# Prompt attention of a hybrid decoder step: two buffers of short probabilities, output rows between the two row maxima, and short transposes ahead of the wide ones where the head pair changes

## The chip, the cores and the metric

One core of a Trainium2 chip runs the kernel. The metric is device time in microseconds, the median of several executions; less is better. All times below are microseconds unless marked ns.

## The reference, cut to what matters

One decoder layer is computed for a prompt of 1024 tokens and for 8 sequences of 8 sampled tokens. The part that the change touches is the causal attention of the prompt: 8 heads, keys and queries of 96 numbers (64 + 32 rotary), values of 64.

```python
sc = attn_scores(qn, qp, k_nope, k_pe)            # 128 queries against 1024 keys
sc = jnp.where(kpos[None, :] <= qpos[:, None], sc, NEG_INF)
p = jax.nn.softmax(sc, axis=-1)
o = jnp.einsum("bhqk,bkhd->bqhd", p.astype(v.dtype), v)
```

Before it come the norms, the input projection and the convolution's inputs; after it the attention of the sampled tokens over 128 cached pages, the output projection, the feed-forward part and the per-layer input.

## The kernel before, in words

Every engine has its own instruction list, written by hand, and the lists meet in semaphores. An engine runs its list in order, so an instruction that waits holds up all behind it.

Prompt attention works on two heads (a head pair c, 0 to 3) at a time. A pair has 8 tiles of 128 queries and two heads, 16 units. They are run as 8 steps (TILES = 8), and STEPS = 32 steps k = 0 to 31 cover the four pairs. Each step holds one **short** unit (g = 0, query tile i = s // 2, so 1, 1, 2, 2, 3, 3, 4, 4 blocks of 128 keys for s = k % 8) and one **wide** unit (g = 1, tile 7 - s // 2, so 8, 8, 7, 7, 6, 6, 5, 5 blocks). `unit_of` (L513) gives this, `seq_of` the place of a unit in the order of the scores.

A unit goes through these stages:

- `scores(g, k)` (PE, L2822 to L2844): query times keys into PSUM, three products per 512 columns for pairs 1 to 3, the plain product for pair 0, and one product that adds the causal mask. Short scores have one bank (4), wide ones two pairs of banks (0-1, 2-3). So short scores of step k wait for the exponential of step k-1 (`prob_ready`, L2827), wide ones for that of step k-2.
- `row_max(g, k)` (DVE, L1979): the negated maximum of each row.
- `expo(g, k)` (ACT, L1366 to L1373): the exponential, from PSUM into a probability tile in SBUF, with the row sum; a second instruction reads the sum out. Wide tiles have two buffers (named arena and glu_s in the trace), short ones one, `prob_s`. `expo` waits until PE has transposed what the buffer held: `pt_done` at `turned(g, k - 1 - g)`, which is the step before for short units and two steps before for wide ones.
- `short_T(k)` and `wide_T(k)` (PE, L2868 and L2855): transposes of the probability blocks into PSUM, short ones to bank 7, wide ones to banks 5 and 6.
- Copies of the transposes to SBUF: `wide_copy` (DVE, L1995; the first four blocks of a wide unit), `long_copy` (ACT, L1382; the rest), and for short units `short_dve` (DVE, L2000) on even steps or `short_act` (ACT, L1387) on odd ones. The next `short_T` and `wide_T` wait for these copies, since their banks are single.

At a pair's last step `pair_end(c)` (PE) multiplies the probabilities by the values (`weigh`, L2882): query tiles 0 to 3 first (needs all short copies), then tiles 4 to 7 in two halves (needs the last wide and long copies). `out_copy(n)` (ACT, L1377) moves a result to `oT`, `out_T(n)` (PE, L2892) transposes it into bank 7, and `out_rows(n)` (DVE, L1986 and L1987) multiplies it by the reciprocal sums and counts `o_evac`. `out_T(2c)` stands between the two halves of the wide weighing; `out_T(2c + 1)` is issued one step later, after the first scores of the next pair.

The lists around the change, for step k:

- PE (L2916 on): scores(0, k+1), scores(1, k+2), at a pair's first step out_T of the pair before, then short_T(k) and wide_T(k); at a pair's first step (k % 8 == 0) wide_T(k) comes first. Its short_T waits for `o_evac` of 2c, since out_T used the same bank 7.
- ACT (L1401 on): long_copy(k-1), at a pair's first step out_copy, up to six `high_qk` (rounded copies of later queries and keys, L1364) and out_copy, then expo(0, k+1), short_act(k) on odd steps, expo(1, k+2), and in pair 0 one high_qk.
- DVE (L2005 on): wide_copy(k-1), at a pair's first step four convolution taps (`taps`, L1793, work for another stage) and out_rows of the pair before, row_max(0, k+1), row_max(1, k+2), at a pair's first step the second out_rows, and short_dve(k) on even steps. After the last step four taps and the last two out_rows.
- POOL: low parts of queries and keys (`low_qk`, L1073), behind ACT's high_qk. SP loads the first cached pages once certain scores are done.

Of the kernel before, what the change touches and what calls it, by code (L numbers as in the profile page):

```python
# [18 lines left out]
P = 128  # L19
# [17 lines left out]
TILES = SEQ // P  # L37
# [24 lines left out]
STEPS = TILES * NH // 2  # L62
# [49 lines left out]
F32 = mybir.dt.float32  # L112
# [35 lines left out]
def build(nc, A, O):  # L148
    ctx = ExitStack()
    with ctx:  # L150
        ctx.enter_context(nc.allow_non_contiguous_dma("weights by slices, gains broadcast"))
        def sb(name, shape, dt=F32):
            return ctx.enter_context(nc.sbuf_tensor(name, shape, dt))

        def sem(name):
            return ctx.enter_context(nc.semaphore(name))
# [26 lines left out]
        causal = sb("causal", [P, P])  # L183
        self_mask = sb("self_mask", [NS, NS])
        inv_n = sb("inv_n", [P, 3 + 3 * NH])
        with nc.sbuf_tensor("prob_s", [P, 512], F32) as prob_s:
            pass
        g_q = sb("g_q", [P, QL])
        g_kv = sb("g_kv", [P, KL])
# [186 lines left out]
        prob = [R.take(SEQ), glu_s[:, :, :, :].rearrange("p a b c -> p (a b c)")[:, 0:SEQ]]  # L376
# [124 lines left out]
        def s_(name):  # L501
            if name not in S:
                S[name] = sem(name)
            return S[name]
# [8 lines left out]
        def unit_of(g, k):  # L513

            s = k % TILES
            return k // TILES, s, 7 - s // 2 if g else s // 2, s % 2

        def seq_of(g, k):

            if k < 2 - (g == 0):  # L520
                return k if g else 2
            return 2 * k if g else 2 * k + 1

        def turned(g, k):

            return 2 * k + (1 if (g == 1) == (k % TILES == 0) else 2)

        def wide_count(k):
            return k + 1 + k // 2 + 1
# [4 lines left out]
        def s_view(g, k):  # L534
            return ps[:, 2 * (k % 2):2 * (k % 2) + 2, :].rearrange("p a n -> p (a n)") if g else ps[:, 4, :]

        def prob_of(g, k):
            return prob[k % 2] if g else prob_s

        def nmax_of(g, k):  # L540
            _, _, i, hp = unit_of(g, k)
            return st(120 + 2 * i + hp)
# [635 lines left out]
        def _(act):  # L1178
# [187 lines left out]
            def expo(g, k):  # L1366
                c, _, i, hp = unit_of(g, k)
                cols = (i + 1) * P
                act.wait_ge(s_("nmax_ready"), seq_of(g, k) + 1)
                if k >= 1 + g:  # L1370
                    act.wait_ge(s_("pt_done"), turned(g, k - 1 - g))
                nc.scalar.activation(prob_of(g, k)[:, 0:cols], s_view(g, k)[:, 0:cols],
                                     ACT.Exp, bias=nmax_of(g, k), accum_out=st(sum_at(c, g, i, hp))).then_inc(s_("prob_ready"), 1)  # L1373

# [373 lines left out]
        def _(dve):  # L1748
# [32 lines left out]
            def taps(count):  # L1781
                for _ in range(count):
                    c, k = next(tap_list, (None, None))
                    if c is None:
                        return
                    if k == 0:
                        if c >= 1:
                            dve.wait_ge(s_("y_ready_c"), c)
                        dve.wait_ge(s_("glu_ready"), 1 + max(j for j, (cc, _) in enumerate(UNITS) if cc <= c))
                        ins = nc.vector.tensor_scalar(y_of(c), glu[:, c, 0:SEQ], tapw[:, c, 0:1], gcol[:, c + COLS["conv_b"][0]:c + COLS["conv_b"][0] + 1],  # L1790
                                                      ALU.mult, ALU.add)
                    else:
                        ins = nc.vector.scalar_tensor_tensor(y_of(c), glu[:, c, k:k + SEQ], tapw[:, c, k:k + 1], y_of(c), ALU.mult, ALU.add)  # L1793
                    if k == CK - 1:
                        ins.then_inc(s_("y_ready_c"), 1)
                    else:
                        ch.link(ins)
# [179 lines left out]
            def row_max(g, k):  # L1977
                dve.wait_ge(s_("scores_done"), seq_of(g, k) + 1)
                nc.vector.tensor_reduce(nmax_of(g, k), s_view(g, k)[:, 0:(unit_of(g, k)[2] + 1) * P], AXX, ALU.max, negate=True)\  # L1979
                    .then_inc(s_("nmax_ready"), 1)  # L1980

            def out_rows(n):
                c, g = n // 2, n % 2
                sums = st(sum_at(c, g), 8)
                dve.wait_ge(s_("out_done"), 4 * c + 2 * g + 2)
                ch.link(nc.vector.reciprocal(sums, sums))  # L1986
                nc.vector.tensor_tensor(attn_tok[:, 4 * g:4 * g + 4, c * P:(c + 1) * P].rearrange("p t (h d) -> p t h d", d=DV),  # L1987
                                        ps[:, 7, :].rearrange("p (t h d) -> p t h d", h=2, d=DV),
                                        sums.rearrange("p (t h) -> p t h", h=2).unsqueeze(3).to_broadcast([P, 4, 2, DV]),
                                        ALU.mult).then_inc(s_("o_evac"), 1)  # L1990
# [14 lines left out]
            for k in range(STEPS):  # L2005
                first = k >= 1 and k % TILES == 0
                if k >= 1:
                    wide_copy(k - 1)
                if first:
                    taps(4)  # L2010
                    out_rows(2 * (k // TILES) - 2)
                if k + 1 < STEPS:
                    row_max(0, k + 1)
                if k + 2 < STEPS:
                    row_max(1, k + 2)
                if first:
                    out_rows(2 * (k // TILES) - 1)
                if k % 2 == 0:
                    short_dve(k)
            wide_copy(STEPS - 1)  # L2020
            taps(4)
            out_rows(NH - 2)
            out_rows(NH - 1)


# [590 lines left out]
        def _(pe):  # L2616
# [206 lines left out]
            def scores(g, k):  # L2823
                c, s, i, hp = unit_of(g, k)
                h = 2 * c + hp
                if k >= 1 + g:
                    pe.wait_ge(s_("prob_ready"), seq_of(g, k - 1 - g) + 1)  # L2827
                if c >= 1 and s < 2:
                    pe.wait_ge(s_("qk_low"), 6 * (c - 1) + SPLIT_FOR[(g, s)])
                for a in range(0, i + 1, 4):  # L2830
                    b = min(a + 4, i + 1)
                    out = s_view(g, k)[:, a * P:b * P]
                    plain = c == 0
                    if plain:
                        last = mm(out, qT[:, h, i, :], kT[:, h, a:b, :].rearrange("p t n -> p (t n)"), start=True, stop=b <= i)
                    else:
                        q = (q_hi[(c + 1) % 2][hp][g][1][0:DQ, (i % 4) * P:(i % 4 + 1) * P], qT_lo_r[h][0:DQ, i * P:(i + 1) * P])
                        kh_r = k_hi[(c + 1) % 2][hp][1][0:DQ, a * P:b * P]
                        mm(out, q[0], kh_r, start=True, stop=False)  # L2839
                        mm(out, q[0], kT_lo_r[h][0:DQ, a * P:b * P], start=False, stop=False)  # L2840
                        last = mm(out, q[1], kh_r, start=False, stop=b <= i)
                    if b > i:
                        last = mm(s_view(g, k)[:, i * P:(i + 1) * P], ident_r, causal_r, start=False, stop=True)
                last.then_inc(s_("scores_done"), 1)  # L2844
# [42 lines left out]
            def out_T(n):  # L2887
                pe.wait_ge(s_("oT_ready"), n + 1)
                if n % 2 == 1:
                    pe.wait_ge(s_("o_evac"), n)  # L2890
                for k in range(4):
                    last = tr(ps[:, 7, k * P:(k + 1) * P], oT[:, k * P:(k + 1) * P], ident[:, :])  # L2892
                last.then_inc(s_("out_done"), 1)

            def pair_end(c):
                k = TILES * c + TILES - 1
                short_wait(k - 1)
                short_wait(k)
                weigh(c, 0, range(4))
                pe.wait_ge(s_("ptA_ready"), wide_count(k))  # L2900
                pe.wait_ge(s_("ptB_ready"), long_count(k))
                weigh(c, 1, range(4))
                out_T(2 * c)
                weigh(c, 1, range(4, 8))
# [11 lines left out]
            for k in range(STEPS):  # L2916
                if k + 1 < STEPS:
                    scores(0, k + 1)
                if k + 2 < STEPS:
                    scores(1, k + 2)  # L2920
                if k >= 1 and k % TILES == 0:
                    out_T(2 * (k // TILES) - 1)
                if k == 0:
                    pe.wait_ge(s_("abs_ready"), 2)
                if k % TILES == 0:
                    wide_T(k)
                    short_T(k)
                else:
                    short_T(k)
                    wide_T(k)  # L2930
                if k % TILES == TILES - 1:
                    pair_end(k // TILES)

            def pair_T(p):
# [383 lines left out]
```

## Time and profile before

| what | value |
|---|---|
| median of 3 runs | 1739.56 us (1739.44 to 1741.32) |
| profiled execution, first to last instruction | 1730.3 us |
| median less that span | 9.3 us |
| PE busy in the span | 1663.6 us, 96% |
| DVE / ACT / POOL busy | 1241.5 (72%) / 660.3 (38%) / 523.4 us (30%) |
| mean granted TensorE clock | 0.992 |
| prompt attention's scores to last transposed output | about 286 to 442 us |

The profiled execution has no other time of its own than its span; it is compared with the median through the 9.3 us around it. A timeline row reads: start, duration, engine, line, operation, count, and in brackets the idle time ahead of it with what ended that. A merged row spans from its first start to its last end, and ends of matmuls are modelled, so two neighbours can overlap; the distance between starts is the better measure of what PE spends.

### The profile page before, as it was taken

To read this page: it belongs to the slowest core of one execution; us is meant where nothing else is said; L and a number is where in the kernel's file an instruction comes from. 1 tells how busy PE (TensorE), PEld (TensorE's weight loads), DVE (VectorE), ACT (ScalarE), POOL (GpSimd) and SP (SyncE) were. 2 spreads that over 40 slices of the span, in tenths; PEclk is the share of its full clock that TensorE was granted. 3 is DMA by queue.
4 is the path that set the end of the run, shared out by engine and by line. 5 is a ranking of instruction groups with operands and counts; after the bars stand their busy time and mean duration, and the time that the engine had idled before them with its cause. 6 is when DMAs were issued, how large, how long until landed. Compare 5 with 4: busy or idle time off the path is not lost.

```text
span 1730.3 us, 28979 instructions
## 1 busy us (share of the span) xinstructions
PE 1663.6 (96%) x10698; PEld 1491.5 (86%) x10698; DVE 1241.5 (72%) x1843; ACT 660.3 (38%) x1240; POOL 523.4 (30%) x353
## 2 busy tenths in 40 slices
PE   8999899999999999989998999999999999999998
PEld 8999787676888888877888999999999888888886
DVE  5486787776788888776689777777777577855444
ACT  5302245655544444454443222232232244542111
POOL 2203596420555555541124222222222000700000
PEclk9999999999999999999999999999999999999999
DMA  6401000001152222302103544444443877662011
GB/s 195 140 1 48 15 1 1 2 1 52 43 166 60 59 57 56 90 19 86 49 25 82 168 151 149 155 143 141 141 141 117 289 249 277 201 213 95 31 45 46
DMA packets 156044, 172.89 MB, mean 100 GB/s; under 512 B 35155, under 2 KB 107376, under 8 KB 155805
## 3 DMA queue, kind: packets, MB, share of 16 engines
q1 hardware_dynamic: 153939, 170.52, 30.7%
q8 instruction: 61, 1.00, 0.2%
q10 hardware_dynamic: 2002, 1.03, 0.2%
q14 instruction: 42, 0.34, 0.1%
HBM read 131.06 MB, written 40.80 MB: 99 GB/s over the span
## 4 chain that ended last, share of the span: by engine, by line
PE 77%; DVE 11%; POOL 5%; ACT 3%; issue 3%; DMA 0%; ACTq 0%; POOLq 0%; DVEq 0%
PE ps L2623 21%; PE ps L2625 20%; PE ps L2624 20%; POOL stats L977 2%; DVE arena L1793 2%; PE ps L3056 2%; PE ps L2882 2%; DVE arena L2188 1%; PE ps L2839 1%; PE ps L2944 1%; PE ps L617 1%; PE ps L2629 1%; POOL arena L1020 1%; PE ps L2630 1%; PE ps L2840 1%
## 5 line engine op out<-in xcount | busy, mean ns | idle before, releaser
L1129 POOL TENSOR_TENSOR arena<-arena,mhalf 128x32 f32<-128x32 f32 x32 | 176.3, 5508 | 134.9 <-DVE arena L2192 134.9
L2623 PE MATMUL ps<-cw_hi,pT_hi 128*128 128x288 f32 x512 | 162.9, 318 | 2.7 <-DVE pT_lo L2080 1.7
L1793 DVE SCALAR_TENSOR_TENSOR arena<-arena,tapw 128x1024 f32<-128x1024 f32 x120 | 161.8, 1348 | 1.7
L2397 DVE TENSOR_TENSOR dn_lo<-dn_raw,dn_hi 128x1024 fp32r<-128x1024 f32 x83 | 114.7, 1392 | 61.7 <-ACT dn_hi L1696 61.0
L2623 PE MATMUL ps<-T_hi,S_hi 128*128 128x272 f32 x528 | 152.7, 289 | 3.6 <-DVE F_B_r L671 1.8
L2624 PE MATMUL ps<-F_B_r,S_hi 128*128 128x272 f32 x528 | 152.3, 288 | 0.0
L2625 PE MATMUL ps<-T_hi,S_lo 128*128 128x272 f32 x528 | 152.0, 288 | 0.0
L2624 PE MATMUL ps<-cw_lo,pT_hi 128*128 128x288 f32 x512 | 151.9, 297 | 0.0
L2625 PE MATMUL ps<-cw_hi,pT_lo 128*128 128x288 f32 x512 | 151.9, 297 | 0.0
L1696 ACT ACTIVATE dn_hi<-dn_raw 128x1024 fp32r<-128x1024 f32 x83 | 87.6, 1059 | 130.9 <-DMA dn_raw<-wt_mid 61.8
L1444 ACT ACTIVATE arena<-ps 128x512 f32<-128x512 f32 x128 | 76.7, 599 | 118.0 <-PE ps L2625 117.9
L2623 PE MATMUL ps<-dn_hi 128*128 128x512 f32 x308 | 120.2, 390 | 0.2 <-DVE U L2315 0.2
L2625 PE MATMUL ps<-dn_hi,dn_lo 128*128 128x512 f32 x308 | 120.0, 390 | 0.0
L2624 PE MATMUL ps<-dn_lo,dn_hi 128*128 128x512 f32 x308 | 119.8, 389 | 0.0
L2623 PE MATMUL ps<-B_hi,A_hi 128*128 128x272 f32 x352 | 102.1, 290 | 1.9 <-issue 1.9
L2623 PEld LDWEIGHTS ps<-T_hi,S_hi 128*128 128x128 f32 x528 | 99.3, 188 | 4.6 <-issue 4.0
L2188 DVE TENSOR_REDUCE arena<-arena 128x8 f32<-128x512 f32 x128 | 87.1, 681 | 21.4 <-ACT arena L1445 20.4
L2625 PE MATMUL ps<-B_hi,A_lo 128*128 128x272 f32 x352 | 101.6, 289 | 0.0
L2623 PEld LDWEIGHTS ps<-cw_hi,pT_hi 128*128 128x128 f32 x512 | 97.5, 190 | 4.7 <-DVE pT_lo L2080 2.1
L2624 PE MATMUL ps<-B_lo,A_hi 128*128 128x272 f32 x352 | 101.3, 288 | 0.0
L2624 PEld LDWEIGHTS ps<-F_B_r,S_hi 128*128 128x128 f32 x528 | 99.4, 188 | 0.0
L2625 PEld LDWEIGHTS ps<-T_hi,S_lo 128*128 128x128 f32 x528 | 99.2, 188 | 0.0
(407 smaller groups left out, 4871.0 us busy)
## 6 DMA issues: line engine op xcount, KB each, us to landing
dn_raw<-act_mid SPq DMA_DIRECT2D x77, 256.0 KB, 2.7
arena<-in_cache_ckv SPq DMA_DIRECT2D x128, 128.0 KB, 2.0
dn_raw<-in_w_down SPq DMA_DIRECT2D x45, 256.0 KB, 3.7
w_raw<-in_w_gate SPq DMA_DIRECT2D x22, 512.0 KB, 4.0
w_raw<-in_w_up SPq DMA_DIRECT2D x22, 512.0 KB, 5.3
arena<-in_w_down SPq DMA_DIRECT2D x22, 512.0 KB, 5.8
act_mid<-arena SPq DMA_DIRECT2D x11, 1024.0 KB, 7.8
wt_mid<-arena SPq DMA_DIRECT2D x11, 1024.0 KB, 4.3
```

The lines of the kernel that those rows point to most:

```text
L977: return nc.gpsimd.tensor_tensor(out, ms, mhalf[0:ms.shape[0], 0:count], ALU.pow)
L1129: nc.gpsimd.tensor_tensor(rstd_k[:, 4 * q:4 * q + 4, :], ms_k[:, 4 * q:4 * q + 4, :], mhalf[:, 0:4 * NH].rearrange("p (g h) -> p g h", h=N ...
L1444: nc.scalar.activation(ksq[n % 2].rearrange("p (a n) -> p a n", a=2), ps[:, bank:bank + 2, kc], ACT.Square)
L1696: nc.scalar.activation(dn_hi[s][1], dn_raw[s], ACT.Copy).then_inc(s_("a_high"), 1)
L1793: ins = nc.vector.scalar_tensor_tensor(y_of(c), glu[:, c, k:k + SEQ], tapw[:, c, k:k + 1], y_of(c), ALU.mult, ALU.add)
L2188: nc.vector.reduce_sum(ms_k[:, g, :], ksq[g % 2].rearrange("p (h d) -> p h d", d=DN), AXX)\
L2397: nc.vector.tensor_tensor(dn_lo_r[s], dn_raw[s], dn_hi[s][0], ALU.subtract).then_inc(s_("a_split"), 1)
L2623: mm(out, left[0], right[0], start=start, stop=False)
L2624: mm(out, left[0], right[1], start=False, stop=False)
L2625: return mm(out, left[1], right[0], start=False, stop=stop)
L2882: last = mm(ps[hp * DV:(hp + 1) * DV, 7 - g, at:512], V[:, j, h * DV:(h + 1) * DV], pT_row(c, hp, g, j), start=(j == 0), stop=(j == 4 * g ...
L3056: last = mm(ps[h, O_BANK, 0:KL + 1], p_tok[:, g, :], pages[s][:, g, :], start=(g < 2), stop=(g >= NPAGE - 1))
```

## The change

The tile `prob_s` becomes two tiles of 512 columns, used by turns (`k % 2`), and short `expo` waits for the transposes two steps back. On PE, out_T of the pair before moves ahead of the wide scores; at a pair's first step (other than step 0) short_T comes before wide_T, as on all steps; and at a pair's last step the wide scores of k+2 move behind short_T and wide_T. On DVE, the second out_rows moves between the two row maxima; the taps at a pair's first step become three, and those after the last step five and two, one group ahead of each out_rows (16 in all, as before). `turned` is changed to fit the order of the transposes.

```diff
@@ -183,7 +183,7 @@
-        with nc.sbuf_tensor("prob_s", [P, 512], F32) as prob_s:
+        with nc.sbuf_tensor("prob_s", [P, 2, 512], F32) as prob_s:
@@ -523,7 +523,7 @@
         def turned(g, k):
 
-            return 2 * k + (1 if (g == 1) == (k % TILES == 0) else 2)
+            return 2 * k + (1 if (g == 1) == (k == 0) else 2)
@@ -535,7 +535,7 @@
         def prob_of(g, k):
-            return prob[k % 2] if g else prob_s
+            return prob[k % 2] if g else prob_s[:, k % 2, :]
@@ -1367,8 +1367,8 @@
                 act.wait_ge(s_("nmax_ready"), seq_of(g, k) + 1)
-                if k >= 1 + g:
-                    act.wait_ge(s_("pt_done"), turned(g, k - 1 - g))
+                if k >= 2:
+                    act.wait_ge(s_("pt_done"), turned(g, k - 2))
@@ -2007,19 +2007,20 @@
                 if k >= 1:
                     wide_copy(k - 1)
                 if first:
-                    taps(4)
+                    taps(3)
                     out_rows(2 * (k // TILES) - 2)
                 if k + 1 < STEPS:
                     row_max(0, k + 1)
+                if first:
+                    out_rows(2 * (k // TILES) - 1)
                 if k + 2 < STEPS:
                     row_max(1, k + 2)
-                if first:
-                    out_rows(2 * (k // TILES) - 1)
                 if k % 2 == 0:
                     short_dve(k)
             wide_copy(STEPS - 1)
-            taps(4)
+            taps(5)
             out_rows(NH - 2)
+            taps(2)
             out_rows(NH - 1)
@@ -2916,19 +2917,20 @@
             for k in range(STEPS):
                 if k + 1 < STEPS:
                     scores(0, k + 1)
-                if k + 2 < STEPS:
-                    scores(1, k + 2)
                 if k >= 1 and k % TILES == 0:
                     out_T(2 * (k // TILES) - 1)
+                if k + 2 < STEPS and k % TILES < TILES - 1:
+                    scores(1, k + 2)
                 if k == 0:
                     pe.wait_ge(s_("abs_ready"), 2)
-                if k % TILES == 0:
                     wide_T(k)
                     short_T(k)
                 else:
                     short_T(k)
                     wide_T(k)
                 if k % TILES == TILES - 1:
+                    if k + 2 < STEPS:
+                        scores(1, k + 2)
                     pair_end(k // TILES)
```

## Rows read from the trace of the kernel before

**Rows 1.** The page's first line: span of the profiled execution.
```profile
span 1730.3 us, 28979 instructions
```

**Rows 2.** Waits from 283 to 442: engine and line, releaser, total us, times, longest.
```profile
ACT prob_s L1372 <- PE ps L2868: 37.7, 28, 3.8
```

**Rows 3.** PE timeline, pair 1: one middle step, then the pair's end.
```profile
350.63 0.82 PE L2855 MATMUL ps<-ident,glu_s 128*128 128x128 f32 x6
351.73 0.50 PE L2839 MATMUL ps<-k_hi,q_hi 96*128 96x512 f32 x1 [0.27 <-ACT prob_s L1372]
...
354.09 0.60 PE L2868 MATMUL ps<-ident,prob_s 128*128 128x128 f32 x4
354.52 0.71 PE L2855 MATMUL ps<-ident,arena 128*128 128x128 f32 x5
355.62 0.33 PE L2839 MATMUL ps<-k_hi,q_hi 96*128 96x128 f32 x1 [0.38 <-ACT prob_s L1372]
...
357.63 0.60 PE L2868 MATMUL ps<-ident,prob_s 128*128 128x128 f32 x4
...
359.42 2.80 PE L2882 MATMUL ps<-arena 128*64 128x512 f32 x18 [0.64 <-ACT arena L1387]
```

**Rows 4.** PE timeline, the change from pair 0 to pair 1.
```profile
331.38 0.33 PE L2839 MATMUL ps<-k_hi,q_hi 96*128 96x128 f32 x1
...
331.88 0.45 PE L2839 MATMUL ps<-k_hi,q_hi 96*128 96x512 f32 x1
...
333.22 0.60 PE L2892 MATMUL ps<-ident,arena 128*128 128x128 f32 x4
333.66 1.04 PE L2855 MATMUL ps<-ident,arena 128*128 128x128 f32 x8
335.49 0.30 PE L2868 MATMUL ps<-ident,prob_s 128*128 128x128 f32 x1 [0.80 <-DVE arena L1987]
336.40 0.38 PE L2839 MATMUL ps<-k_hi,q_hi 96*128 96x256 f32 x1 [0.61 <-ACT prob_s L1372]
```

**Rows 5.** DVE timeline at the same change of pairs.
```profile
333.42 1.09 DVE L1979 TENSOR_REDUCE stats<-ps 128x1 f32<-128x896 f32 x1 [1.05 <-PE ps L2843]
...
334.65 0.69 DVE L1987 TENSOR_TENSOR arena<-ps,stats 128x512 f32<-128x512 f32 x1
```

**Rows 6.** ACT timeline: an output copy, then the end of pair 1.
```profile
331.50 0.60 ACT L1377 ACTIVATE arena<-ps 128x512 f32<-128x512 f32 x1 [1.77 <-PE ps L2882]
...
354.79 0.69 ACT L1372 ACTIVATE prob_s<-ps,stats 128x512 f32<-128x512 f32 x1 [1.68 <-PE ps L2868]
...
355.55 1.11 ACT L1372 ACTIVATE arena<-ps,stats 128x1024 f32<-128x1024 f32 x1
...
356.65 0.27 ACT L1382 ACTIVATE arena<-ps 128x128 f32<-128x128 f32 x1
```

**Rows 7.** DVE timeline, the end of pair 1.
```profile
352.79 0.69 DVE L1979 TENSOR_REDUCE stats<-ps 128x1 f32<-128x512 f32 x1 [0.82 <-PE ps L2843]
354.29 1.22 DVE L1979 TENSOR_REDUCE stats<-ps 128x1 f32<-128x1024 f32 x1 [0.81 <-PE ps L2843]
355.43 0.68 DVE L2000 COPY arena<-ps 128x512 f32<-128x512 f32 x1
```

**Rows 8.** Stretches: length, busy us and instructions of PE, PEld, DVE, ACT, POOL, then granted clock.
```profile
298.00:310.00 12.00, 11.55 (x60) 8.05 (x60) 7.30 (x12) 10.54 (x24) 6.15 (x4) 1.00 0.01 2
370.00:374.00 4.00, 2.60 (x20) 2.16 (x19) 3.00 (x6) 1.46 (x5) 4.00 (x4) 1.00 0.00 0
374.00:378.00 4.00, 4.00 (x21) 3.92 (x20) 1.96 (x3) 1.72 (x5) 0.04 (x1) 0.57 0.00 0
```

**Rows 9.** DVE timeline, the taps and output rows after the last step.
```profile
430.88 3.92 DVE L1793 SCALAR_TENSOR_TENSOR arena<-arena,tapw 128x1024 f32<-128x1024 f32 x3
...
437.08 0.20 DVE L1986 RECIPROCAL stats<-stats 128x8 f32<-128x8 f32 x1 [1.43 <-PE ps L2892]
...
440.67 0.20 DVE L1986 RECIPROCAL stats<-stats 128x8 f32<-128x8 f32 x1 [2.66 <-PE ps L2892]
```

## The prediction

> **What bounds the kernel now.** I read the page, then the waits inside prompt attention, then PE, ACT and DVE in order of time there. The span is 1730.3 us [rows 1], 9.3 less than the median of 1739.56; I work in the span's durations and subtract the gain from the median. PE sets the pace of this stage: it has a few short gaps in every step and the other engines wait for it. The largest wait is ACT's, 37.7 us in 28 waits of the short exponential for the short transposes [rows 2]: with one `prob_s`, expo(0, k+1) can't start before short_T(k) has ended, though its row maximum is there long before. At the end of pair 1 that maximum ended at 352.79 + 0.69 = 353.48 [rows 7] and the exponential began at 354.79 [rows 6], 1.3 us later. PE pays because scores(0, k+2) need that exponential's PSUM bank.
>
> What a gap costs I take from starts. Four short transposes take 354.52 - 354.09 = 0.43 [rows 3], so 0.11 each. Six wide ones should take 0.64, but the next scores start 1.10 after them: 0.46 lost. Five should take 0.55: 0.55 lost before the scores of 355.62. Four short and five wide ones from 357.63 should take 0.99, and the weighing starts at 359.42: 0.80 lost [rows 3]. The two steps ahead, read the same way, lose 0.34 and 0.22.
>
> **Term A, the change of pairs (3 times).** Before, 331.38 to 336.40, 5.02 us [rows 4]. The second out_rows stands on DVE behind the wide row_max of 333.42, ends at 335.34 [rows 5] and lets short_T go at 335.49; the exponential behind it lets the scores go at 336.40. After, in PE's new order: scores(0) 0.50 (331.38 to 331.88); out_T waits for ACT's out_copy, which ended 0.72 after the scores' start (331.50 + 0.60 [rows 6]), with 0.14 for the signal, as DVE to PE takes (335.34 to 335.49): 0.36 idle, which the wide scores used to cover; out_T 0.44; wide scores 1.34 (331.88 to 333.22); short_T 0.11; wide_T 8 x 0.11 = 0.88. Together 3.63. The out_rows starts after out_T (modelled end W + 0.86 + 0.60, W the start of this stretch), takes 0.9 (0.20 [rows 9] and 0.69) and ends near W + 2.4; short_T is reached at W + 2.64, so it no longer waits. The exponential for the next scores has been done since about W + 1.5. Gain 1.39. What is late next: wide row_max, now behind out_rows, still starts when its scores end, but the long_copy behind expo(1, 10) lands near W + 5.6, and wide_T(9) is reached then; I put 0.1 against it. 3 x 1.3 = **3.9 gained**.
>
> **Term B, middle steps of pairs 1 to 3.** With two buffers expo(0, k+1) follows its row maximum. Between the end of short scores and the start of the next PE works the wide scores and both sets of transposes, 1.14 + 0.35 + 0.64 = 2.1 at its shortest; the chain row_max 0.69, exponential 0.69 plus its read-out of 0.19, and signals is 1.8 [rows 6, 7]. So it fits, with little to spare, and the losses go: (0.46 + 0.34 + 0.22) x 3 = **3.1 gained**.
>
> **Term C, the pair's end (3 times; the last pair has no wide scores to move).** Moving scores(1, k+2) behind wide_T(k) takes away the cover of four things. Let S be where the wide scores of step 14 end on PE (354.09, short_T's start [rows 3]).
> - DVE's row_max of 1024 starts at S + 0.20 (354.29), the short copy at S + 1.34 and it ends at S + 2.02 [rows 7]. The next short_T needs it and is now reached after 0.44 + 0.55 + 0.50 = 1.49: it starts at S + 2.17, 0.68 idle.
> - ACT's exponential of 1024 starts at S + 1.46 here, and its long_copy ends at 356.65 + 0.27 = 356.92, S + 2.83 [rows 6]; after row_max alone (ending S + 1.42) it could be no earlier by more than 0.1. The next wide_T, reached at S + 2.61, starts at S + 2.97 to 3.05, about 0.43 idle.
> - The moved scores (1.51, from 355.62 + 0.50 to 357.63) then fill the wait for short_act, so the 0.80 ahead of the weighing goes.
> - But row_max, exponential and long_copy of the last step now come after them: 0.2 + 1.22 + 0.1 + 1.37 + 0.14 = 3.05 after the scores' end, and PE has only the first weighing of 2.3 in between (16 of the instructions whose first 18 take 2.80 [rows 3]): 0.75 idle before the second.
>
> New idle 0.68 + 0.43 + 0.75 = 1.86, old 0.55 + 0.80 = 1.35. 3 x 0.51 = **1.5 lost**. In the last pair old and new come out alike.
>
> **Term D, pair 0.** Its order at step 0 is kept, the scores are plain, and ACT also has a high_qk in each step: it is busy 10.54 of 12 us [rows 8]. So ACT's copies hold wide_T back as soon as the exponential doesn't. PE's losses before the pair's end are 2.4 in all there, the upper end; the lower is 0. Replayed step by step the exponential comes earlier but PE then waits for long_copy: about **1.1 gained**, nearer the middle.
>
> **Small edits.** DVE's taps stay 16. Three in place of four at a change of pairs free out_rows sooner, where it waits for out_T anyway. After the last step the fifth tap costs 1.3 (3.92 for three), against an idle 1.43 ahead of out_rows; two more cost 2.6 against 2.66 ahead of the last [rows 9]. They just fit; if not, 0.1 of PE's time. SP's page loads and POOL's page set-up start on counts of scores that come earlier, and are needed at 442. What follows attention starts earlier as a whole. The first products after each new wait run some 0.05 longer: **0.3 lost**.
>
> **Sum:** 3.9 + 3.1 - 1.5 + 1.1 - 0.3 = 6.3, so 1739.56 - 6.3 = **1733.3 us**.
>
> **The clock.** From 374 to 378, right after PE was busy only 2.60 of 4 us at a change of pairs, the granted clock was 0.57, partly the 1.2 GHz level; the two other changes of pairs show 1.00. At most 4 x 0.43 = 1.7 us went there [rows 8]. I leave it out of the sum. If the fuller change of pairs keeps the clock up, the time is 1731.6. The Trainium skill ("TensorE: Matmul & The Clock Gate", Part 1, What's actually happening) says that the clock follows how busy the array has been; by that rule the sum would be 8.0. The same page (Part 4, PE-mode transpose) says that transposes don't count as busy in the same way, which speaks against the change: see the second rival.
>
> **Rivals.**
> 1. *The clock is kept up as well*: term A removes 1.39 of idle in each 5 us that came before the fall. Against: it fell once in three. 1731.6; chance 0.3.
> 2. *The clock falls at the pair's end*. From S on PE would do 1.49 of work, 0.68 idle, 0.44 work, 0.43 idle, 0.55 work, and of this only 0.50 is no transpose. Were transposes to count little, the clock could go to 1.2 GHz three times, at up to 1.7 each, 5.1 lost: 1738.4. For it: the row of 374. Against: from 354.09 to 355.62 and from 357.63 to 359.42, transposes and idle alone, and no fall. The page's rule on transposes gives the same case. To end **slower** by 0.2% it must cost (6.3 + 3.5) / 3 = 3.3 at each end, twice the stretch seen, for instance through the 8.6 us of weighing: 1743 or more. Chances 0.08 and 0.05.
> 3. *Term B gives nothing*: the chain row_max, exponential has 0.3 to spare at its tightest and DVE's wide_copy or ACT's long_copy stands before it. Then 3.1 and D are missing: 3.9 - 1.5 - 0.3 = 2.1, 1737.5. Against: ACT's 37.7 us of waiting for the transposes. Chance 0.12.
> 4. *The buffer doesn't do it*: another wait holds expo as before. None stands in its list but `nmax_ready`; this is rival 3 at its extreme.
>
> **How the numbers follow.** Forecast 0.45, rivals 0.3, 0.13, 0.12. About 0.2%, 3.5 us, is what a measurement of this kernel can tell from no change. The range leaves out the slower case and part of rival 2: 1730.6 (8.0 and 1 us more from terms B and D) to 1737.6. Faster takes the forecast, the first rival and a sliver of the third: 0.78; same 0.16; slower 0.06.
>
> **What would show it.** Right: at the change of pairs scores(0, 8c+2) start some 3.6 after scores(0, 8c+1), with no wait for L1987; middle steps show no gap before L2839; ACT's wait of prob_s for L2868 nearly goes, in favour of DVE L1979; the pair's end shows three new idles before L2868, L2855 and inside L2882, named DVE L2000 and ACT L1382. Wrong: idles there above 2.5 us, a granted clock below 1 at the pairs' ends, or gaps kept in the middle steps.

## The result, and the profile after

| | kernel before | changed kernel |
|---|---|---|
| median, first comparison (5 runs each) | 1740.55 us (1739.44 to 1743.59) | 1726.76 us (1725.28 to 1729.48) |
| ratio, 95% interval | | 0.9929 [0.9912, 0.9947] |
| median, second comparison (11 and 6 runs, another chip) | 1739.2 us | 1728.31 us, ratio 0.9941 [0.9926, 0.9957] |
| span of the profiled execution | 1730.3 us | 1725.3 us |
| first scores to first page product, in that profile | 286.17 to 443.85, 157.7 us | 285.97 to 435.93, 150.0 us |
| from there to the end | 1286.5 us | 1289.4 us |

The change is worth 13.8 us in the first comparison, where 6.3 were forecast and the range ended at 1730.6. Attention became 7.7 us shorter, close to the forecast and to its first rival (8.0), and the rest came from somewhere that the profile of before did not show. Each run lists its own span: the changed kernel's profiled execution took 1727.51, 2.2 more than its span of 1725.3. The kernel before had been read from an execution with a span of 1730.3, while its median was 9.3 above that. Those 9.3 are not all launch and return. That the range was missed doesn't hang on the first comparison: 1728.31 of the second lies below it too.

First the part that the working could see. PE's timeline of the changed kernel at the end of pair 0 and of pair 1 (answers to [rows 3] and [rows 4]; PE's lines are one higher now):

```profile
332.04 0.33 PE L2840 MATMUL ps<-k_hi,q_hi 96*128 96x128 f32 x1
...
332.81 0.66 PE L2893 MATMUL ps<-ident,arena 128*128 128x128 f32 x4
333.22 0.47 PE L2840 MATMUL ps<-k_hi,q_hi 96*128 96x512 f32 x1
...
334.60 0.28 PE L2869 MATMUL ps<-ident,prob_s 128*128 128x128 f32 x1
334.81 1.07 PE L2856 MATMUL ps<-ident,arena 128*128 128x128 f32 x8
335.64 0.36 PE L2840 MATMUL ps<-k_hi,q_hi 96*128 96x256 f32 x1
...
349.14 0.82 PE L2856 MATMUL ps<-ident,glu_s 128*128 128x128 f32 x6
349.71 0.48 PE L2840 MATMUL ps<-k_hi,q_hi 96*128 96x512 f32 x1
...
352.05 0.60 PE L2869 MATMUL ps<-ident,prob_s 128*128 128x128 f32 x4
352.49 0.71 PE L2856 MATMUL ps<-ident,arena 128*128 128x128 f32 x5
352.96 0.30 PE L2840 MATMUL ps<-k_hi,q_hi 96*128 96x128 f32 x1
...
354.22 0.63 PE L2869 MATMUL ps<-ident,prob_s 128*128 128x128 f32 x4 [0.62 <-DVE arena L2000]
355.03 0.73 PE L2856 MATMUL ps<-ident,glu_s 128*128 128x128 f32 x5 [0.18 <-ACT arena L1382]
355.52 0.47 PE L2840 MATMUL ps<-k_hi,q_hi 96*128 96x512 f32 x1
...
357.14 2.37 PE L2883 MATMUL ps<-arena 128*64 128x512 f32 x16
360.02 3.65 PE L2883 MATMUL ps<-arena 128*64 128x512 f32 x16 [0.51 <-ACT arena L1382]
```

- The change of pairs takes 335.64 - 332.04 = 3.60 (3.63 forecast, 5.02 before). The wait for the output rows is gone.
- In the middle steps six transposes are followed by the next scores after 0.57, no gap (1.10 before).
- The pair's end has exactly the three new idles: the short transposes start 2.17 after those of the step before (2.17 forecast), the wide ones at 2.98 (2.97 to 3.05 forecast), and the second weighing starts 2.88 after the first, whose instructions need 2.30, so 0.58 late (0.75 forecast).

From the first short scores of one pair to those of the next (366.50 - 332.04) PE takes 34.46, where it took 36.67. In the views of waits the row of 37.7 us, ACT for L2868 [rows 2], is gone; ACT now waits for the row maxima:

```profile
ACT arena L1372 <- DVE stats L1979: 10.7, 6, 2.5
ACT glu_s L1372 <- DVE stats L1979: 8.5, 4, 2.7
```

### The profile page after: what moved, and what is told of

Its sections match the earlier page's. It is cut to its first block, busy times and chain, and to the rows that moved or that the text cites. A ratio compares the mean times of both kernels' runs of the same rounds, so it can differ in the third digit from the quotient of the medians.

```text
span 1725.3 us, 28979 instructions
## 1 busy us (share of the span) xinstructions
PE 1661.4 (96%) x10698; PEld 1490.8 (86%) x10698; DVE 1242.0 (72%) x1843; ACT 660.1 (38%) x1240; POOL 523.8 (30%) x353
## 4 chain that ended last, share of the span: by engine, by line
PE 75%; DVE 11%; POOL 5%; issue 4%; ACT 2%; SPq 2%; DMA 1%; POOLq 0%; DVEq 0%; ACTq 0%
PE ps L2624 20%; PE ps L2626 20%; PE ps L2625 20%; POOL stats L977 2%; PE ps L3058 2%; DVE arena L1793 2%; PE ps L2856 1%; PE ps L2946 1%; PE ps L617 1%; PE ps L2883 1%; DVE arena L2189 1%; SPq L762 1%; SPq L771 1%; POOL arena L1020 1%; PE ps L2630 1%
```

## The experiments

**What differs between two executions of one kernel.** The kernel before, unchanged, again.

> The kernel before, unchanged, profiled and timed again. The first profiled execution had a span of 1730.3 us, while the five timed ones took 1739.4 to 1743.6; the changed kernel's timed ones lie 2.3 above their spans. Theory 1 (the change acts in prompt attention alone and the rest of the 13.8 us lies in how executions differ): this kernel's spans scatter, some near 1730 and some near 1739, and the attention stage takes 157.7 us (first scores to first page product) within 2 us in each. Theory 2 (the first profile was from another state of the chip, and something after attention gains as well): spans here are all near 1737 to 1741, and the stages after attention take some 6 us more than the 1286 of the first profile.

Measured: 1736.59 us median of 12 (1731.22 to 1742.71), ratio 0.9998 [0.9982, 1.0014]. Its profiled span was 1734.1, attention 159.2, what follows 1289.1. The spans scatter widely, as theory 1 has it, and the first profile had been of a fast execution; what follows attention is not 6 us longer, so theory 2 falls. Over all 62 executions of this kernel that list their clock the mean granted clock sorts the times: 31 with a clock of 0.989 or less have a mean of 1740.4 us, 11 with 0.992 or more 1734.6. Call span times (one less the mean granted clock) the time lost to the low clock:

| executions | mean span | lost to the clock | the rest |
|---|---|---|---|
| before, 62 | 1736.2 | 18.4 | 1717.8 |
| changed, 11 | 1725.4 | 14.9 | 1710.5 |

So 7.3 us of the mean gain of 10.8 are there at any clock, and about 3.5 are clock, give or take 2 by the scatter of the 11. (The clock is listed to 0.001, 1.7 us, so single executions are not to be read this way, only means. The product is rather too large: between the two groups above it differs by 8.3 us, their spans by 5.8, as if some falls came while PE had little to do.)

**Where the clock falls.** Two more profiles of the kernel before.

> Another profile of the kernel before, to see where the granted clock falls. Theory 4: executions above 1738 show two or three falls within 4 us after a change of head pairs (about 336, 373 and 411), each costing 1.4 to 1.8 us; those below 1736 show none or one there. Rival: the extra falls of slow executions lie outside attention.

> As the run before it: one more profile of the kernel before, for the place of the clock's falls. Theory 4: an execution above 1738 shows two or three falls right after changes of head pairs. Rival: the falls lie outside attention.

They took 1741.16 and 1737.91 us, with attention stages of 162.4 and 162.5 and 1289.5 and 1285.4 behind them. Stretches of the first around its changes of pairs, columns as in [rows 8]:

```profile
336.00:340.00 4.00, 3.02 (x21) 2.49 (x20) 2.33 (x5) 0.21 (x2) 4.00 (x3) 1.00 0.00 0
340.00:344.00 4.00, 3.57 (x20) 3.44 (x21) 2.66 (x5) 2.58 (x8) 1.41 (x2) 0.78 0.00 0
344.00:348.00 4.00, 4.00 (x24) 3.64 (x23) 2.04 (x5) 2.44 (x6) 0.00 (x0) 0.79 0.00 0
...
376.00:380.00 4.00, 2.59 (x17) 2.06 (x16) 2.79 (x6) 1.93 (x5) 3.56 (x3) 0.98 0.00 0
380.00:384.00 4.00, 4.00 (x21) 3.92 (x20) 2.13 (x3) 1.61 (x4) 0.00 (x0) 0.60 0.00 0
```

And its timeline at the first of the two:

```profile
339.52 0.30 PE L2868 MATMUL ps<-ident,prob_s 128*128 128x128 f32 x1 [0.80 <-DVE arena L1987]
340.43 0.39 PE L2839 MATMUL ps<-k_hi,q_hi 96*128 96x256 f32 x1 [0.61 <-ACT prob_s L1372]
...
342.49 1.91 PE L2855 MATMUL ps<-ident,glu_s 128*128 128x128 f32 x8
344.05 0.56 PE L2839 MATMUL ps<-k_hi,q_hi 96*128 96x256 f32 x1
```

PE had 1.75 us of idle in the 5 us of the change. After it the eight transposes of the next step take 1.56 from start to start (342.49 to 344.05), where the first profile of this kernel has 0.88 for the same eight (338.36 to 339.24), and the granted clock from 342.5 to 344 is 0.50, the 1.2 GHz level. The second execution shows the same two falls (0.86 and 0.71 from 340 to 348, 0.57 at 380 to 384). The first profile of all had shown one of the two ([rows 8]), the profile of the unchanged kernel's repeat none. That makes 5 falls in the 12 changes of pairs of the four profiles of this kernel, and none in the 27 of the nine profiles of all other kernels here.

By the granted clock each of the five takes 1.7 us away (4 x (0.22 + 0.21) at 340 to 348, 4 x (0.02 + 0.40) at 376 to 384). In time it costs 1.5, to be read in the first profile, whose pair 1 has no fall and pair 2 one: from 331.38 [rows 4] to 368.05 are 36.67, from there to 406.19 38.14.

```profile
368.05 0.33 PE L2839 MATMUL ps<-k_hi,q_hi 96*128 96x128 f32 x1
...
406.19 0.33 PE L2839 MATMUL ps<-k_hi,q_hi 96*128 96x128 f32 x1
```

So the four profiles put 5 x 1.5 / 4 = 1.9 us of falls behind the changes of pairs in a mean execution. The three slower ones have a longer fall as well, at 292 to 304 in pair 0, which the first lacks: their pair 0 takes 48.3 to 48.5 us, that of the first 45.2.

That these falls are caused by the idles, and are the clock's share of the gain, was tested by filling the idles with work and nothing else:

```diff
+            def fill_idle(k):
+                pe.wait_ge(s_("prob_ready"), seq_of(1, k + 1) + 1)
+                fill(2, ident_r[0:DQ, :], k_hi[(k // TILES + 1) % 2][0][1][0:DQ, 0:512], 3)
...
             for k in range(STEPS):
+                if k > TILES and k % TILES == 1:
+                    fill_idle(k - 1)
...
                     wide_T(k)
+                    if k:
+                        fill_idle(k)
                     short_T(k)
```

> The kernel before with three products of 512 columns (results never read, 0.23 each) put into each of the two idles at the three changes of head pairs; the wide scores' free bank takes them. Nothing else is changed, so no wait should move by more than 0.1. Over 35 executions the kernel before loses 17.7 us to the low clock on the mean (span times one less the granted clock), the changed kernel 14.1, and 1718.3 against 1710.7 us are left without it. Theory 4 (the part beyond 7.7 us is the clock: the idle changes of pairs, 1.75 us idle in 5, make it fall in most executions): mean granted clock rises from 0.990 to 0.992 and the median falls by 3 to 5 us, to about 1735. Rival (the falls lie elsewhere, or are chance): clock and median as before, 1739.6 within 1.5.

Measured: 1732.5 us median of 11 (1731.34 to 1737.64), ratio 0.9972 [0.9958, 0.9985]. The mean granted clock is 0.9921, 13.7 us lost to it, and the rest is 1717.8, as before. Its PE timeline at the first change of pairs:

```profile
333.13 1.04 PE L2855 MATMUL ps<-ident,arena 128*128 128x128 f32 x8
333.93 0.93 PE L2635 MATMUL ps<-k_hi,ident_r 96*128 96x512 f32 x3
334.97 0.30 PE L2868 MATMUL ps<-ident,prob_s 128*128 128x128 f32 x1
335.02 0.94 PE L2635 MATMUL ps<-k_hi,ident_r 96*128 96x512 f32 x3
335.88 0.39 PE L2839 MATMUL ps<-k_hi,q_hi 96*128 96x256 f32 x1
```

From the eight transposes to the next scores it is 2.75, as before (336.40 - 333.66 = 2.74 [rows 4]), so no wait moved; 18 products whose results nobody reads make the kernel 7 us faster at the median and 5 on the mean (by the interval of the ratio 2.6 to 7.3). With the rest unchanged this is clock alone, and with no part of the change in it: that idles at the changes of pairs cost clock is shown, and theory 4 holds in kind. Its size isn't settled: the four profiles would give 1.9, and all three places falling each time 4.5. This run's profile has no fall in the whole stage (156.2 us), but the one of pair 0 comes ahead of all fillers, so that it is missing there is chance.

The Trainium skill ("TensorE: Matmul & The Clock Gate", Part 1, What's actually happening) says that the throttled clock is the default and activity releases it. In direction the trace agrees. But its table lets the clock fall after a stretch that is idle throughout, while here 0.95 and 0.80 us of idle with a transpose between them were enough in 5 cases of 12: the measurement decides.

**The parts of the change.** The buffer alone:

```diff
-        with nc.sbuf_tensor("prob_s", [P, 512], F32) as prob_s:
+        with nc.sbuf_tensor("prob_s", [P, 2, 512], F32) as prob_s:
...
-            return prob[k % 2] if g else prob_s
+            return prob[k % 2] if g else prob_s[:, k % 2, :]
...
-                if k >= 1 + g:
-                    act.wait_ge(s_("pt_done"), turned(g, k - 1 - g))
+                if k >= 2:
+                    act.wait_ge(s_("pt_done"), turned(g, k - 2))
```

> The second short probability buffer alone, all orders as before. Theory 1 by the replay: the middle steps lose their gaps (3.1 to 3.8 us), the 0.80 at each change of pairs behind the short transpose goes (2.4), the 0.95 for the output rows stays, each pair's end loses 0.55 of idle before the short scores and 0.36 of the 0.80 before the weighing (4 x 0.9 = 3.6), pair 0 gives 1.1: about 10 us less than before in the attention stage, so 2 more than the whole change gave. Theory 3 (the order is what brings the gain, the buffer little): under 4 us.

The orders alone (the changed kernel with these three places undone):

> All orders of the change, but one short probability buffer. Theory 1: 1.4 gained at each of three changes of pairs, the gaps of the middle steps stay, 0.5 lost at each of three pairs' ends: 2.6 us less than before in attention. Theory 3: most of the 7.7 us.

The changed kernel with the wide scores back ahead of the transposes at a pair's last step, run twice:

```diff
-                if k + 2 < STEPS and k % TILES < TILES - 1:
+                if k + 2 < STEPS:
                     scores(1, k + 2)
...
-                    if k + 2 < STEPS:
-                        scores(1, k + 2)
                     pair_end(k // TILES)
```

> The changed kernel with one part undone: at a pair's last step the wide scores stay ahead of the short and wide transposes. Theory 1: the three idles at a pair's end (0.66 + 0.34 + 0.58 by the changed kernel's trace) shrink to one of about 0.44 before the weighing: 3 x 1.1 to 1.4 = 3.5 to 4 us faster than the changed kernel, 11 to 12 in all in attention. Rival: moving the scores was needed to cover the wait for the short copy, and undoing it costs 0.6 at each end: 2 us slower than the changed kernel.

> The changed kernel again, on the chip of the next two runs, to compare with them and with the kernel before. All theories: 1725 to 1729, its median near 1726.8, mean granted clock 0.992, no fall of the clock within 4 us of a change of head pairs (332, 366, 401).

> The changed kernel with the wide scores kept ahead of the transposes at a pair's end, again, beside the changed kernel on one chip. Theory 1: 3 to 4 us faster than it (its cycle of a head pair was 32.9 us against 34.5), 1723 to 1724. Rival (the earlier difference was chance between chips): the same within 1.

| kernel | median (lowest to highest), runs | ratio to before | cycle of a pair | rest without clock |
|---|---|---|---|---|
| before | 1739.6, 62 runs | | 36.67 | 1717.8 |
| buffer alone | 1723.22 (1721.64 to 1725.73), 6 | 0.9917 [0.9896, 0.9938] | 33.39 | 1707.9 |
| orders alone | 1734.34 (1732.48 to 1736.24), 12 | 0.9973 [0.9961, 0.9985] | 35.76 | 1716.7 |
| changed | 1728.31 (1725.30 to 1730.14), 6 | 0.9941 [0.9926, 0.9957] | 34.46 | 1710.5 |
| scores kept | 1723.96 (1720.32 to 1726.13), 6 | 0.9920 [0.9898, 0.9942] | 32.95 | 1706.7 |
| scores kept, beside the changed one | 1722.83 (1720.90 to 1725.28), 6 | 0.9912 [0.9897, 0.9926] | | 1707.0 |

The buffer brings the gain, and more than the whole change does. It takes 9.9 us off the rest where 10 were expected, the orders 1.1 (2.6 expected; their cycle is 0.91 shorter, 0.9 expected). The orders alone are yet 4.3 us faster on the mean, 3.3 of it clock: their change of pairs takes 3.60 like that of the changed kernel, without the two idles, while the gaps of the middle steps are left. With both, one order takes back part of what the buffer gave: keeping the wide scores in place makes the changed kernel 5.5 us faster on one chip (1728.31 to 1722.83). Of this 4.6 are seen in the stage, 1.5 at the end of each of pairs 1 and 2 and 1.6 at the end of pair 0 (from its short transposes to pair 1 12.90 instead of 14.47), the remainder is scatter or clock. The rival, that the scores had to move, falls. In the changed kernel's repeat the median of 1728.31 came within the 1725 to 1729 expected, and no fall stood at a change of pairs. PE's timeline of that kernel at the end of pair 1:

```profile
355.40 0.60 PE L2869 MATMUL ps<-ident,prob_s 128*128 128x128 f32 x4
355.84 0.71 PE L2856 MATMUL ps<-ident,glu_s 128*128 128x128 f32 x5
356.78 5.81 PE L2883 MATMUL ps<-arena 128*64 128x512 f32 x32 [0.23 <-ACT arena L1387]
```

One idle is left: from 355.84, five transposes take 0.47 and the weighing starts 0.94 later, 0.47 lost, where the changed kernel lost about 0.7 + 0.4 + 0.6 in three idles. In the buffer alone the 0.80 for the output rows stays, in its profile as the 369.16 row, and the clock still fell less (13.2 lost, and no fall at its three changes of pairs): without the second idle of 0.80 behind it, the first seems not enough. That was not tested by itself.

```profile
369.16 0.30 PE L2868 MATMUL ps<-ident,prob_s 128*128 128x128 f32 x1 [0.80 <-DVE arena L1987]
```

**Two tries at the last idle.** First the weighing head by head, since only the second head needs the last short copy, into bank 4, because bank 7 is still being read by that copy (left out below: the numbers of the banks, and the wait for the exponential of the next short scores, which frees bank 4):

```diff
-                    for hp in range(2):
+                    for hp in hps:
...
-                short_wait(k)
-                weigh(c, 0, range(4))
+                weigh(c, 0, range(4), [0])
+                short_wait(k)
+                weigh(c, 0, range(4), [1])
```

> The changed kernel with the wide scores kept ahead of the transposes (as in the run with the scores kept), and with the first weighing written to the bank of the short scores and done head by head, so that its first half no longer waits for the last short copy. Theory 1: the idle of 0.45 before the weighing goes at all four pair ends, 1.5 to 1.8 us less than with the scores kept: about 1722.3, 0.07 to 0.1% under it. Rival: the wait for the exponential of the next short scores, which now frees that bank, takes its place: no gain.

Measured: 1726.35 us (1724.71 to 1726.98, 5 runs), 2.4 slower than with the scores kept, and the rest 5.0 more (1711.7); the cycle of a pair is 34.15 instead of 32.95. Neither theory: the idle went, and the weighing itself grew. Its row in that kernel, and what follows:

```profile
358.44 7.36 PE L2883 MATMUL ps<-arena 128*64 128x512 f32 x32
365.73 0.66 PE L2893 MATMUL ps<-ident,arena 128*128 128x128 f32 x4
```

With the scores kept the same 32 instructions have the row of 356.78 above, and the next ones start at 362.52. So 7.29 from start to start against 5.74. The 16 whose order was left alone have a pitch of 0.43 for each two, 3.44; what is left for the other 16 is 3.85 head by head and 2.30 in turns. It isn't a wait for the last short copy: ACT had that done at 358.60, 1.4 before the second head's first product. Nor is a product slower by itself: in turns two products of 512 columns start together, 0.01 to 0.04 apart, and the next two 0.43 later; head by head one starts every 0.43. Second, the short scores of the next pair behind both transposes:

```diff
-                if k + 1 < STEPS:
+                if k + 1 < STEPS and k % TILES < TILES - 1:
                     scores(0, k + 1)
...
                 if k % TILES == TILES - 1:
+                    if k + 1 < STEPS:
+                        scores(0, k + 1)
                     pair_end(k // TILES)
```

with the row maximum and the exponential of both units exchanged to match on DVE and ACT, and the count of the scores changed to fit. The wide scores stay ahead of the transposes here too.

> As the run before, and at the last step of a pair (not the last pair) the short scores of the next pair come after both transposes instead of ahead of the wide scores; DVE takes their row maximum and ACT their exponential after the wide ones, so ACT's copy of the last short unit no longer stands behind that exponential. Theory 1: the short scores' 0.50 covers the idle of 0.45 before the weighing at three of four pair ends: 1.3 us faster than the run before, about 1722.5, within its scatter, but to be seen in the cycle of a head pair (32.9 to 32.5). Rival: the last long_copy, now behind one more exponential, makes the second weighing wait, or the wide transposes wait for theirs: the cycle stays at 32.9 or grows.

Measured: 1722.74 us (1720.58 to 1723.65, 6 runs), ratio to before 0.9904 [0.9889, 0.9919]. Its PE timeline at the end of pair 1:

```profile
354.71 0.60 PE L2879 MATMUL ps<-ident,prob_s 128*128 128x128 f32 x4
355.25 0.74 PE L2866 MATMUL ps<-ident,glu_s 128*128 128x128 f32 x5
355.75 0.31 PE L2850 MATMUL ps<-k_hi,q_hi 96*128 96x128 f32 x1
...
356.32 5.81 PE L2893 MATMUL ps<-arena 128*64 128x512 f32 x32
```

The idle of 0.47 is down to 0.07, and the transposes ahead of it start 0.1 to 0.2 late for their copies, so the cycle is 32.67, 0.28 shorter, not 0.45. In the medians the two can't be told apart (1722.74 and 1722.83). Either is some 5.5 us ahead of the changed kernel, and none can be told from the buffer alone (1723.22, on another chip).

## Why the prediction was wrong

Right in kind, wrong in size: the forecast of 1733.3 and its range miss 1726.8. The step that failed is the clock, left out of the sum because of the frame in which the rows were read; second comes term B. Of the 13.8 us, 6.3 were forecast. Term B adds 1.1 (the stage's gain at any clock is 7.3 by the means), clock about 3.5, and 3.0 is the luck of two medians of five: by the means of all executions the gain is 10.8. By its steps:

- **The frame.** "I work in the span's durations and subtract the gain from the median" took the 9.3 us between span and median for a constant around the kernel. Launch and return are 2.2 to 2.3 in every run. The other 7 are what the median execution takes longer than the one whose rows were read, which stands with the fastest of 62. The slower profiles place most of it at falls of the clock: that of 1741.16 is 4.7 us longer in attention, where its clock loses 5.1 more, and 3.0 longer behind it, where it loses 1.7 more. Not all of that was to be won: in attention 3.4 of the 5.1 lie in pair 0.
- **The clock, the step that failed.** "I leave it out of the sum", at most 1.7 for one fall, rested on one execution. In those of 1741.16 and 1737.91 it fell at two changes of pairs of three. Filling the idles gave 5 us on the mean and 7 at the median; the change gave about 3.5 on the mean. The four profiles of before account for 1.9 at these places; whether the remainder of the 3.5 is scatter or lies elsewhere stays open. The first rival had the mechanism, the place and the right sign, but one fall's price (1.7), and so ended at 1731.6. That its 8.0 is close to the 7.7 between the two profiled stages is luck: the one fall that the first profile had (1.5) is gone, but the changed kernel's has one of its own in pair 0, and the 7.7 is there without clock.
- **Term A** held: 3.60 against 3.63.
- **Term B** was undersized. Gaps were counted from a pitch of 0.11 per transpose; the changed kernel does six in 0.57 and five in 0.47. From the scores of 336.40 to the short transposes of 354.09 [rows 3, 4] the kernel before took 17.69, the changed one 16.41 (335.64 to 352.05): 1.28 gained, 0.92 forecast with A's allowance. This makes 1.1 us over three pairs.
- **Term C** held to 0.02: from the short transposes of the step before the last to the next pair 14.45 (366.50 - 352.05), before 13.96 (354.09 to 368.05): 0.49 lost, 0.51 forecast. The parts were off by more and made up for each other: the second weighing's 0.75 came as 0.58 (its 3.05 adds up to 3.03), the other two idles came some 0.05 longer. And its meaning was missed. It was entered as a loss to be carried, while the same kind of working, as in the expectation of the run with the scores kept, leaves only 0.44 idle with two buffers and the scores in place: moving them cost 1.5 in each cycle.
- **Term D** (1.1) and the small edits can't be checked closely: a fall at 294 to 298 lies in pair 0 of the changed profile. From the short scores of step 1 (294.02 and 293.82) to pair 1, 37.36 before stand against 38.22 less 1.5 to 1.7 for the fall, 0.6 to 0.8 gained; as term C's 0.5 is lost in the same stretch, D came to some 1.1 to 1.3.
- **The second rival** fell: PE idles and transposes at the pair's end as it says, and neither profile of the changed kernel shows a fall there. Nor does the Trainium skill's rule that transposes don't count as busy in the same way ("TensorE: Matmul & The Clock Gate", Part 4, PE-mode transpose) bring the fall that was derived from it.
- **The third and fourth rivals** fell with the gaps of the middle steps and with the run of the buffer alone.

Taken together, the expected 6.3 in attention came as 7.7 by the profiles and 7.3 by the means, and clock falls avoided added about 3.5 on the mean. What follows attention took 1285.4 to 1289.5 us in all profiles of either kernel, with no side.

## What to carry to other kernels

Hold the profiled execution's span against the times of many runs before using it as a base: if median less span is more than launch and return of a sister kernel (here 9.3 against 2.2), the profile has caught a rare execution, and what it lacks (here clock falls) may be part of what an edit can win. Two idles of under 1 us close together (here 0.95 and 0.80) can cost nearly as much again through the clock, 1.5 for a fall, and filling them is a cheap test of that. Take a change apart even when it wins: here one line of order gave back a third of what the buffer brought.

## What the runs showed of the hardware

The order of products on two halves of the array matters: 16 instructions with weights of 64 columns each (moving 512 down to 128 columns), the halves in turns, take 2.30 us, the same 16 with one half first and then the other 3.85. The Trainium skill ("TensorE: Matmul & The Clock Gate", Part 3, The mechanism) says that products on different tiles of the array run at the same time; the two times and the starts given with that run agree with it.

One stretch of low clock behind a change of pairs costs 1.5 us of time (36.67 to 38.14 for a pair), and whether it comes differs from one execution to the next of an unchanged kernel, whose times go from 1731.2 to 1743.6 us in all. The fall at 292 to 304, in pair 0, is in 10 of the 13 profiles and in kernels of every kind here. By the granted clock it takes 3.4 us in eight of them and 1.7 in the changed kernel's two; in the kernel before it makes pair 0 3.1 to 3.3 us longer. Its cause stays open, and so does whether the change shortens it; no run was made on it.
